# Log decays of the state-space rounds: a broadcast row subtracted on Pool, in place of a product on Pool and a matmul on PE

**Profiler page.** One profiled execution on the slowest core, in us unless ns is written; L12 is line 12 of the kernel. 1 busy time (PEld: TensorE's weight loads), 2 busy tenths in 40 slices (PEclk: granted clock), 3 DMA queues, 4 the chain that ended last, 5 costly groups with the idle time before them and its releaser, 6 DMA issues. The chain is left out here.

```text
span 1502.3 us, 24211 instructions
## 1 busy us (share of the span) xinstructions
PE 1203.6 (80%) x8745; PEld 761.0 (51%) x8745; DVE 625.1 (42%) x1337; ACT 234.5 (16%) x646; POOL 201.0 (13%) x402
## 2 busy tenths in 40 slices
PE   5899999999997698877699999849676767742774
PEld 3576676667665354655466665435333333421442
DVE  2135644655555466233100000247544445441564
ACT  1112232233223144122000000000000000000001
POOL 3014432443233212011000000000000000000001
PEclk9789999999998799899899999859888889876897
DMA  6033344234421225144675670089999999998794
GB/s 197 20 85 88 91 136 115 87 96 131 122 81 33 59 48 142 54 145 137 142 223 115 140 237 0 0 351 419 426 426 427 428 428 429 428 428 334 292 425 180
DMA packets 164072, 305.94 MB, mean 204 GB/s; under 512 B 19938, under 2 KB 147362, under 8 KB 151346
## 3 DMA queue, kind: packets, MB, share of 16 engines
q1 hardware_dynamic: 161122, 300.45, 55.4%
q0 software_dynamic: 1280, 4.20, 1.2%
q10 hardware_dynamic: 1616, 0.55, 0.2%
HBM read 293.27 MB, written 11.90 MB: 203 GB/s over the span
## 5 line engine op out<-in xcount | busy, mean ns | idle before, releaser
L671 PE MATMUL psg<-stretch 128*128 128x336 f32 x512 | 161.2, 480 | 11.3 <-DVE h_sample_out L649 9.6
L1804 PE MATMUL php<-w_gate_up,x_gathered 128*32 128x256 f32 x1408 | 109.6, 480 | 68.1 <-DMA w_gate_up<-in_w_exp_up 51.3
L671 PEld LDWEIGHTS psg<-stretch 128*128 128x128 f32 x512 | 104.5, 206 | 69.9 <-DVE h_sample_out L649 15.4
L1727 DVE TENSOR_TENSOR xtok<-xtok,scattered 128x1024 f32<-128x1024 f32 (+1 forms) x99 | 117.7, 1217 | 28.9 <-PE scattered L1821 28.9
L1804 PEld LDWEIGHTS php<-w_gate_up,x_gathered 128*32 128x32 f32 x1408 | 56.0, 136 | 121.2 <-issue 80.9
L586 DVE SCALAR_TENSOR_TENSOR x_conv<-x_padded,conv_wh,x_conv 128x360 f32<-128x360 f32 x96 | 57.0, 594 | 102.4 <-ACT x_conv L535 91.5
L1804 PE MATMUL php<-stretch,x_gathered 128*32 128x256 f32 x704 | 55.1, 482 | 51.0 <-DMA stretch<-in_w_exp_up 51.0
L1718 DVE SCALAR_TENSOR_TENSOR h_gate<-h_tanh,php 128x128 f32<-128x128 f32 x33 | 9.5, 288 | 199.9 <-ACT h_tanh L1669 170.0
L680 PE MATMUL psg<-stretch 128*128 128x256 f32 (+1 forms) x384 | 84.5, 380 | 0.0
L1342 PE MATMUL psm<-stretch,w_merge 128*128 128x336 f32 x256 | 76.3, 458 | 7.0 <-DMA w_merge<-in_w_in 7.0
L1304 DVE SCALAR_TENSOR_TENSOR mix_part<-gate_tanh,psm 128x336 f32<-128x336 f32 x16 | 7.4, 500 | 178.7 <-PE psm L1350 178.7
(11 more groups left out here) (434 smaller groups left out, 1837.7 us busy)
## 6 DMA issues: line engine op xcount, KB each, us to landing
w_down<-in_w_exp_down SPq DMA_DIRECT2D x33, 2048.0 KB, 38.2
w_gate_up<-in_w_exp_gate SPq DMA_DIRECT2D x22, 2048.0 KB, 33.0
w_gate_up<-in_w_exp_up SPq DMA_DIRECT2D x22, 2048.0 KB, 37.6
stretch<-in_w_exp_gate SPq DMA_DIRECT2D x11, 2048.0 KB, 32.5
stretch<-in_w_exp_up SPq DMA_DIRECT2D x11, 2048.0 KB, 37.0
stretch<-in_w_in SPq DMA_DIRECT2D x16, 1024.0 KB, 5.3
stretch<-in_w_in SPq DMA_DIRECT2D x16, 512.0 KB, 7.4
h<-in_state_ssm SPq DMA_DIRECT2D x16, 512.0 KB, 5.0
```

What stands on the lines that cost most here:

```text
L671: mm = pe.matmul(ps[m][:, 0:T], wg[:, k, P * m:P * m + P], S["xnT"][:, k, :], start=(k == 0), stop=(k == KT - 1))
L1727: return v.tensor_tensor(x, x, sc[0:r, :, c:c + 256], ALU.add)
L1804: mm = pe.matmul(ph[h][32 * j:32 * j + 32, :], xg[x][:, k, :], w_gu[w][:, :, k, P * j:P * j + P], start=(k == 0), stop=(k == KT - 1))
```

**Old kernel.**

| quantity | value |
|---|---|
| time, median of 3 runs | 1496.38 us (1492.72 to 1500.06) |
| time of the profiled execution | 1503.96 us |
| span of its profile | 1502.3 us |
| mean granted PE clock | 0.888 of full speed |
| busy, share of the span | PE 80%, PE weight load 51%, DVE 42%, ACT 16%, Pool 13% |
| PE, from 300.9 to 312.0 us (z of one round) | 11.10 of 11.10 us busy, granted clock 1.00, DMA share 0.67 |
| PE, from 312.0 to 331.0 us (chunks of this round) | 16.55 of 19.00 us busy, granted clock 0.91, DMA share 0.17 |
| PE, from 331.0 to 351.0 us (channels of the next) | 20.00 of 20.00 us busy, granted clock 0.91, DMA share 0.40 |

**Reference program.**

```python
acum = jnp.cumsum(dtc * A.reshape(g, r), axis=2)          # running sum of dt*A in the chunk, per head
seg  = acum[:, :, :, None] - acum[:, :, None, :]          # log decay from key j to row i
lmat = jnp.exp(jnp.where(mask, seg, -jnp.inf))            # mask: j <= i
cb   = jnp.einsum('bcign,bcjgn->bcijg', Cc, Bc)
y_diag = jnp.einsum('bcijgr,bcjgrp->bcigrp', cb[..., None] * lmat * dtc[:, :, None], xc)
```

**Change tried.** The setup makes the running sums a second time with the heads on the partitions (three matmuls into `ps[3]`), ACT copies them to `acT`, and SP stores them to a DRAM tensor of 32 x 336. ACT also copies the running sums with the rows on the partitions to a new tile `ac`. In each round SP loads the 4 rows of the group, broadcast to all 128 partitions, into `acb`, once Pool is through with the group before. Pool subtracts `ac` from `acb`, drains, and takes the minimum with 0 in place, for each of the three tiles, where it made the product. ACT takes the exponential from this SBUF tile. PE's matmul on the product is gone, and with it the bound on ACT by `seg_ps`. The entries above the diagonal are masked by C times B afterwards, as before.

```diff
@@ -89,6 +89,7 @@
         sp_z = tsb("sp_z", [P, 3, 48])
         dta_rep = tsb("dta_rep", [NS, NH, HP])
         a_neg = tsb("a_neg", [P, 32])
+        acT = tsb("acum_rows", [NH, T])
         ps = [ctx.enter_context(nc.psum_tensor(f"ps{i}", [P, 512], F32)) for i in range(8)]
         x_in, par_in, w_in_ready, kv_out = sem("x_in"), sem("par_in"), sem("small_w_in"), sem("kv_out")
         consts, xn_ok, tr_ps, tr_ev = sem("consts"), sem("xn_ok"), sem("tr_ps"), sem("tr_ev")
@@ -127,7 +128,9 @@
             sp.dma_start(o[0:256, :].rearrange("(t p) c -> p t c", p=P), S["lf"][:, 0:2, :]).then_inc(kv_out, 16)
             sp.dma_start(o[256:272, :], S["lf"][64:80, 2, :]).then_inc(kv_out, 16)
             sp.dma_start(A["lf_s"].rearrange("a b l h -> (a b l) h"), S["lf"][0:64, 2, :]).then_inc(kv_out, 16)
-            sp.wait_ge(kv_out, 144)
+            sp.wait_ge(cum_ev, 5)
+            sp.dma_start(S["acum_dram"], acT[:, :]).then_inc(kv_out, 16)
+            sp.wait_ge(kv_out, 160)
 
         @block.gpsimd
         def _(pool):
@@ -214,6 +217,9 @@
             act.wait_ge(cum_ps, 2)
             act.activation(S["dec_s"][:, :, :], ps[3][:, 0:128].rearrange("p (a s) -> p a s", s=8),
                            ACT.Exp).then_inc(cum_ev, 1)
+            act.activation(acT[:, :], ps[3][0:NH, 128:128 + T], ACT.Copy).then_inc(cum_ev, 1)
+            for t, r in enumerate(ROWS):
+                act.activation(S["ac"][0:r, t, :], ps[0][0:r, 32 * t:32 * t + 32], ACT.Copy)
 
         @block.vector
         def _(v):
@@ -342,6 +348,9 @@
             mm.then_inc(cum_ps, 1)
             for a in range(16):
                 mm = pe.matmul(ps[3][:, 8 * a:8 * a + 8], dta_rep[:, 2 * a:2 * a + 2, :], S["seg8"][:, :],
+                               start=True, stop=True)
+            for t, r in enumerate(ROWS):
+                mm = pe.matmul(ps[3][0:NH, 128 + COL[t]:128 + COL[t] + r], S["dta"][0:r, t, :], le[t][0:r, 0:r],
                                start=True, stop=True)
             mm.then_inc(cum_ps, 1)
 
@@ -385,7 +394,8 @@
         h0 = tsb("h0", [P, 2, NSEQ, N])
         h0t = tsb("h0_t", [P, NSEQ, 256])
         cx = tsb("c_spread", [P, 9, 80])
-        r4, e4 = tsb("dta_tri", [P, 3, 512]), tsb("decay", [P, 3, 512])
+        acb = tsb("acum_bc", [P, 4, T])
+        r4, e4 = tsb("log_decay", [P, 3, 512]), tsb("decay", [P, 3, 512])
         cbm = tsb("cb_masked", [P, 3, P])
         xdt, xw, dx = tsb("x_dt", [P, 3, 256]), tsb("x_wend", [P, 3, 256]), tsb("x_skip", [P, 3, 256])
         bm = tsb("b_by_seq", [NS, NSEQ, N])
@@ -401,8 +411,8 @@
         z_ps, z_th, z_ev, f_ps, f_ev, f_pad, tap0, taps, f_th, silu, compact = (
             sem(n) for n in ("z_ps", "z_th", "z_ev", "f_ps", "f_ev", "f_pad", "tap0", "taps", "f_th", "silu",
                              "compact"))
-        tok_ps, tok_ev, r4_ok, seg_ps, e4_ok, cb_ps, cbm_ok, m_ok, x_ok, b_ok = (
-            sem(n) for n in ("tok_ps", "tok_ev", "r4_ok", "seg_ps", "e4_ok", "cb_ps", "cbm_ok", "m_ok", "x_ok",
+        tok_ps, tok_ev, r4_ok, acb_in, e4_ok, cb_ps, cbm_ok, m_ok, x_ok, b_ok = (
+            sem(n) for n in ("tok_ps", "tok_ev", "r4_ok", "acum_in", "e4_ok", "cb_ps", "cbm_ok", "m_ok", "x_ok",
                              "b_ok"))
         ht_ps, ht_ev, st_ps, hp_ok, y_ps, y_raw, y_sqd, y_rs, y_n, yt_ps, yt_ev = (
             sem(n) for n in ("ht_ps", "ht_ev", "st_ps", "hp_ok", "y_ps", "y_raw", "y_sqd", "y_rs", "y_n", "yt_ps",
@@ -415,7 +425,6 @@
         ssm_s = A["ssm_s"].rearrange("a s h p n -> (a s) (h p) n")
         ssm_p = A["ssm_p"].rearrange("a b h p n -> (a b h p) n")
         le = [S["tri_le"], S["tri_le"], S["tri_le2"]]
-        gt = [S["tri_gt"], S["tri_gt"], S["tri_gt2"]]
         block = ctx.enter_context(nc.Block())
 
         def tile_of(g, m):
@@ -441,9 +450,17 @@
                 sp.dma_start(ssm_p[bass.ds(g * 256, 256), :].rearrange("(a q) n -> q a n", q=P),
                              hpo[:, :, :]).then_inc(states_sent, 16)
 
+            def load_acum(g):
+                sp.dma_start(acb[:, :, :].rearrange("p h c -> p (h c)"),
+                             S["acum_dram"].rearrange("(g h) c -> g (h c)", h=4)[bass.ds(g, 1), :]
+                             .rearrange("o c -> (o c)").partition_broadcast(P)).then_inc(acb_in, 16)
+
+            load_acum(0)
             load_h(0)
             with sp.Fori(1, G) as g:
 
+                sp.wait_ge(r4_ok, 3 * g)
+                load_acum(g)
                 sp.wait_ge(f_ps, 4 * g)
                 load_group_channels(sp, A, S, g)
                 sp.wait_ge(z_ps, 3 * g)
@@ -462,6 +479,7 @@
             sp.wait_ge(wf_in, 48 * G)
             sp.wait_ge(wz_in, 16 * G)
             sp.wait_ge(h0_in, 32 * G)
+            sp.wait_ge(acb_in, 16 * G)
 
         @block.gpsimd
         def _(pool):
@@ -472,11 +490,14 @@
             pool.memset(yss[:, :], 1.0).then_inc(zero_ok, 1)
             with pool.Fori(0, G) as g:
 
+                pool.wait_ge(acb_in, 16 * g + 16)
                 for t, r in enumerate(ROWS):
-                    pool.tensor_tensor(r4[0:r, t, :].rearrange("k (h i) -> k h i", h=4)[:, :, 0:r],
-                                       bc(le[t][0:r, 0:r].unsqueeze(1), [r, 4, r]),
-                                       bc(S["dta"][0:r, t, bass.ds(4 * g, 4)].unsqueeze(2), [r, 4, r]),
-                                       ALU.mult).then_inc(r4_ok, 1)
+                    d = r4[0:r, t, :].rearrange("k (h i) -> k h i", h=4)[:, :, 0:r]
+                    pool.tensor_tensor(d, acb[0:r, :, COL[t]:COL[t] + r],
+                                       bc(S["ac"][0:r, t, bass.ds(4 * g, 4)].unsqueeze(2), [r, 4, r]),
+                                       ALU.subtract)
+                    pool.drain()
+                    pool.tensor_scalar(d, d, 0.0, None, ALU.min).then_inc(r4_ok, 1)
 
                 for m in range(4):
                     pool.tensor_copy(xp[:, m, 275:363].rearrange("p (s w) -> p s w", w=11)[:, :, 0:3],
@@ -547,9 +568,9 @@
                     act.wait_ge(tok_ps, 3 * g + t + 1)
                     act.activation(tok[0:r, t, :], ps[t][0:r, 0:384], ACT.Copy).then_inc(tok_ev, 1)
                 for t, r in enumerate(ROWS):
-                    act.wait_ge(seg_ps, 3 * g + t + 1)
+                    act.wait_ge(r4_ok, 3 * g + t + 1)
                     act.activation(e4[0:r, t, :].rearrange("k (h i) -> k h i", h=4)[:, :, 0:r],
-                                   ps[4 + t][0:r, 0:4 * r].rearrange("k (h i) -> k h i", h=4),
+                                   r4[0:r, t, :].rearrange("k (h i) -> k h i", h=4)[:, :, 0:r],
                                    ACT.Exp).then_inc(e4_ok, 1)
                 for b in range(4):
                     act.wait_ge(ht_ps, 4 * g + b + 1)
@@ -697,12 +718,6 @@
                     mm.then_inc(cb_ps, 1)
 
                 pe.wait_ge(z_ev, 3 * g + 3)
-                for t, r in enumerate(ROWS):
-                    pe.wait_ge(r4_ok, 3 * g + t + 1)
-                    pe.matmul(ps[4 + t][0:r, 0:4 * r], gt[t][0:r, 0:r],
-                              r4[0:r, t, :].rearrange("k (h i) -> k h i", h=4)[:, :, 0:r],
-                              start=True, stop=True).then_inc(seg_ps, 1)
-
                 pe.wait_ge(h0_in, 32 * g + 32)
                 for b in range(4):
                     if b:
@@ -1897,6 +1912,7 @@
                             ("iota", [P, BLK])):
             sb(name, shape)
         sb("blk_e", [1, NOVER + 2], I32)
+        S["acum_dram"] = nc.dram_tensor("acum_by_head", [NH, T], F32, kind="Internal").ap()
 
         S["hn"] = S["yT"][:, :, :].rearrange("p k t -> p (k t)")[:, 0:3 * D].rearrange("p (t d) -> p t d", t=3)
 
@@ -1923,7 +1939,7 @@
                         ("self01", [NS, NSEQ, P]), ("conv_wh", [P, 4, 32]), ("conv_bh", [P, 32]),
                         ("sc_t", [P, NSEQ, 3, 32]), ("k", [P, 3, 256]), ("v", [P, 3, 256]),
                         ("kT", [P, 2, T]), ("lf", [P, 3, 16]), ("c_q", [P, 3, 16]), ("ncT", [16, T]),
-                        ("lf_rep", [NS, 16, 8]), ("dt", [P, 3, 32]), ("dta", [P, 3, 32]), ("eac", [P, 3, 32]),
+                        ("lf_rep", [NS, 16, 8]), ("ac", [P, 3, 32]), ("dt", [P, 3, 32]), ("dta", [P, 3, 32]), ("eac", [P, 3, 32]),
                         ("w_end", [P, 3, 32]), ("dec", [P, 3, 32]), ("dec_s", [P, 16, 8]), ("dskip", [P, 32])):
                     sb(name, shape, stack=mixers)
                 with ExitStack() as setup_sems:
```

**After the run.** New time over old: 1.026, so slower.

| quantity | before | after |
|---|---|---|
| time, median of the runs | 1498.22 us (4 runs, 1492.72 to 1503.97) | 1538.43 us (4 runs, 1530.74 to 1541.31) |
| ratio after / before | | 1.026, 95% interval 1.0204 to 1.0316 |
| span of the profiled execution | 1502.3 us | 1529.1 us |
| mean granted PE clock | 0.888 | 0.867 |

The change makes the kernel 40 us slower. The profiled execution after is the fastest of its four, so the two traces differ by 26.8 us and not by 40; the other three executions after have a mean granted clock of 0.859 to 0.862.

What follows compares the result with a forecast made beforehand. The prediction took PE to bound the rounds' long stretches and a Pool chain the short middle one. With 0 to -2 us for the rounds and +1 us once, it forecast 1496 us, range 1487 to 1504 us.

Steps and rivals of the forecast that it cites:

- Pool bounds this stretch: Short middle stretch of each SSD round: PE already waits 0.92 us for Pool's last product, whose chain starts no sooner.
- PE's wait for Pool: Before the third tile's state matmul in each round: expected to grow from 0.9 to about 3.3 us.
- the added work: Pool's longer work, padding copies a few tenths late for one tile; setup and first round about 1 us in all.
- Pool's three subtractions and minima: On Pool in each round, replacing three products of 3.74 us: estimated at 7 to 8 us.
- The round to keep its length: SSD rounds: removing PE's 2.46 us a round only lengthens its wait for Pool; 0 to -2 us for the rounds.
- The one other outcome: Pool chain shortens as DVE's and Pool's work overlap differently; rounds gain 1.2 us each, 1487 us; 13% for over 0.5% faster.
- a slower one: Whole kernel slower by over 0.5%: given a 10% chance.

**Why the prediction was wrong.**

**The main cause of the outcome is the granted clock of PE.** The change takes three matmuls of 2.46 us in all out of each of eight rounds, from a stretch in which PE has to wait for Pool anyhow. With them gone PE is idle there for 2.69 us in place of 0.92, in three pieces, and busy for 2.81 of the 5.5 us ahead of its next long piece of work in place of 4.58. Behind that the clock falls to half for about 10 us in each round, where before it fell for about 3.4 us in every second one. Sixteen output matmuls take 3.67 us and not 2.00, and a round takes 54.6 us and not 48.9 or 50.5, which makes 34.4 us over the eight rounds of the profiled pair of executions. With the three matmuls put back and their results unread, and everything else of the change kept, the kernel took 1502.4 us, against 1498.7 before and 1538.4 with the change alone. With only the matmuls taken out of the kernel before, its rounds took 54.61 us, without any of the change's other work. (The total of that kernel, 1498.9 us, is not comparable: its decays differ, and the router gave it one block of expert work less, 34 us.)

**Right: Pool bounds this stretch, and taking PE's work out of it gains nothing.** The prediction said that the third tile's state matmul would start no sooner, and that PE's wait for Pool would grow from 0.9 to about 3.3 us a round. From the start of z (PE's gate matmuls) to that matmul it is 17.96 us in both kernels. PE's waits for Pool grew to 2.47 us, in two pieces, with 0.22 us for ACT beside them.

**Right, within what can be told: the added work is nearly free.** The prediction put Pool's three subtractions and minima at 7 to 8 us, a few tenths too late for the first tile of the channels. They and the drains took 8.2 us (341.68 to 349.86), and ACT waited 0.21 us for the padding copies behind them. That small wait is partly the low clock's doing, which held up the channels too: with the matmuls put back it was 0.6 to 0.9 us in six of the eight rounds. In the first round with the change the wait was 7.4 us, on an engine with slack. With the matmuls back, the change as a whole cost 0.2% (0.01% to 0.42%), 3 to 4 us; the prediction had 1 us for it.

**Wrong: "The round to keep its length".** The prediction took PE's longer wait for harmless, since nothing on the path started later. That step fails because it held the durations behind the wait fixed: its sum has 0 to -2 us for the rounds and no term for the clock, and the rounds took 34.4 us more. The trace before the change already spoke against it: over the 19 us of the chunks PE's clock was 0.91 and not 1.00, and with 2 us slices the fall stands 2 to 3 us behind the end of PE's wait for Pool, in each round of 50.5 us and in none of 48.9. Rounds of two lengths in turn, with the same instructions, could have been read as a warning that this wait already moved the clock. The one other outcome that the prediction described was a faster one, 1487 us; for a slower one it had a chance of 10% and no mechanism.

The Trainium skill, in TensorE: Matmul & The Clock Gate, Part 1, says that throttled is the default state of this clock and that activity releases it. This case's traces agree as far as they go: two levels, 1.00 and 0.50, and a low one that comes behind waits of PE and goes while PE works. The same page, under "HAM oscillation", describes a kernel in which a wait for a transfer lets the clock fall again and again, once in each pass of a loop; here it falls in each round behind a wait for Pool, with 17.1 us at half clock in each of the later rounds. In its Part 4 the page says that a transpose on this engine does not count as busy in the same way. No run here shows it or speaks against it: the matmuls helped alike ahead of the transposes (1502.4 us) and behind them (1504.1 us), but no run left the transposes out.

What stays open is why the clock falls longer: the runs show that work in the wait decides it, but they do not part how long PE is idle from how much it does there, nor show what tips a kernel from one pattern of rounds to the other. And the profiled pair accounts for 34.4 us in the rounds against 40.2 between the medians. The other executions with the change had a lower mean clock (0.859 to 0.862 against 0.867), and their rounds were not read.

**What to carry to other kernels.**

A matmul in a stretch where TensorE waits is not idle cost to be removed: before work is taken off TensorE there, read the granted clock in slices of 1 or 2 us behind the wait, and compare rounds that do the same work. If the length of like rounds alternates and the clock dips behind the wait, less work can make the kernel slower; matmuls whose results nobody reads, put into the wait, tell cheaply whether it is the clock. When an experiment changes values that steer a router or a branch, compare the stage that it touches in the trace and not the total: here one block of expert work, about 34 us, hid the whole effect.

**What the runs showed of the hardware.**

- The rounds settle into a pattern. The same instructions gave rounds of 48.9 and 50.5 us in turn before, 54.61 us every time after from the third round on, and 56.8, 54.4 and 52.7 us in turn with the matmuls moved behind the channels.
- Between two patterns one execution can tip over on the way. With one matmul of three back, the rounds went 48.6, 50.5, 48.6, 53.0 and then stayed at 54.6 us, and nine runs of this kernel spread over 34 us, where 18 of the kernel before spread over 13.
- A fall of the clock that is filled away can come back at the next wait: with 0.86 us of matmul more a round the fall behind the first wait was gone, and the one at the next channels grew, so that only 4 us of 1498 were gained. In the profiled execution the long rounds had 6.8 us at half clock, as before.
- TensorE's busy share hides all this: it was 80% in both kernels, with 42 matmuls fewer and 13.9 us more of busy time after the change.
